# Modulation entries of a transformer stack: from GpSimd and TensorE columns to VectorE row sums in the weight ring

### Which function is being tuned?

```python
cond = jax.nn.silu(c)                        # 1 x 1024
for i in range(2):
    mod = cond @ ada_w[i] + ada_b[i]         # ada_w[i]: 1024 x 6144
    sh1, sc1, g1, sh2, sc2, g2 = jnp.split(mod, 6, axis=-1)
    h = modulate(rmsnorm(x, norm_g[i, 0]), sh1, sc1)
    x = x + g1 * mixer(h)                    # i = 0: attention, i = 1: state space
    h = modulate(rmsnorm(x, norm_g[i, 1]), sh2, sc2)
    x = x + g2 * ffn(h)                      # i = 0: feed-forward, i = 1: experts
```

### What does the change do?

The weights of the twenty later groups are stored transposed on the host, so that a tile of 128 rows by 1024 holds all weights of 128 entries. These tiles are put in the weight ring, four a group, between the tiles of the blocks; VectorE multiplies each by the condition, which lies as a row on all partitions, and sums every row in the same instruction (`dot_dve`). The GpSimd loads and sums and TensorE's column matmuls are left out. The norm at the start moves ahead of the first weight splits on VectorE, which are now done two at a time, and the attention block's output projection is interleaved with the last heads, with other banks.

```diff
     def load(self, s):
             if old.kind == "w":
                 s.wait_ge(*self.c.lo.val(old.m))
+            elif old.kind == "dot":
+                s.wait_ge(*self.c.dv.val(old.label))
...
     def low(self, v, times=1):
-        for t in self.cut[self.n_lo:self.n_lo + times]:
+        while times and self.n_low < len(self.tiles):
+            t = self.tiles[self.n_low]
+            self.n_low += 1
+            if t.kind == "dot":
+                v.wait_ge(*self.landed(t))
+                self.dot(v, t, self.slot(t))
+            if t.kind != "w":
+                continue
+            times -= 1
...
+    def dot_dve(self, v, x, w):
+        dv, o = self.c.dv, x.label[1]
+        v.wait_ge(*self.c.ac.val("crow"))
+        v.e.scalar_tensor_tensor(out=w, in0=w, scalar=1.0, in1=self.crow, op0=ALU.mult, op1=ALU.mult,
+                                 accum_out=self.acols[:, o:o + 1]).then_inc(*v.up(dv, x.label))
+        if o % 4 == 3:
+            v.wait_ge(*v.tail)
+            v.wait_ge(self.s_small, 16 * 9)
+            a = self.acols[:, o - 3:o + 1]
+            v.e.tensor_tensor(a, a, self.gw["ada_b"][:, o - 3:o + 1], ALU.add).then_inc(*v.up(dv, ("col", o // 4)))
...
-    def ada_gp(self, g, n):
...
-                g.e.tensor_tensor(w, w, cb, ALU.mult).then_inc(*g.up(K.c.gp))
-                g.wait_ge(*g.tail)
-                g.e.tensor_tensor(acc, acc, w, ALU.add).then_inc(*g.up(K.c.gp))
...
     # Start.act
+        a.e.dma_start(K.crow, bcast(K.A["c_row"], D)).then_inc(K.s_cond, 16)
...
+        a.e.activation(K.crow, K.crow, ACT.Silu).then_inc(*a.up(K.c.ac, "crow"))
...
     # Mla.tiles: 24 tiles among those of the attention block
+        out += [wo[i] for i in (0, 1, 4, 5, 2, 3, 6, 7)]
+        dots = {4: 1, 5: 1, 6: 1, 7: 1, 22: 1, 23: 1} | {m: 2 for m in range(13, 22)}
+        rest = sum((self.K.dot_tiles(n) for n in (4, 5, 8, 9, 6, 7)), [])
...
     # Mla.slot_pe, slot_act, slot_dve: the output projection beside the last heads
-        if h in self.COL:
-            K.col_pe(t, self.COL[h])
+        if h >= 14:
+            self.wo_pe(t, (h - 14) // 2, [h % 2 * 2])
...
+        if h >= 15:
+            self.K.W.hi(a)
...
+        if h >= 15:
+            self.K.W.low(v)
...
     # Mla.dve
-        K.W.low(v, NSPLIT)
-        self.start.norm_dve(v)
+        self.start.scale_dve(v)
+        self.start.shift_dve(v)
+        K.W.low(v, 2)
         for key, b, tt, k0, hi, lo in self.x_pieces():
             K.parts_dve(v, key, b, hi, lo)
+        K.W.low(v, 2)
...
     # Ffn.steps: four tiles a step in the first feed-forward
+            up, dots = self.up_tiles(j), self.K.dot_tiles(10 + j) if self.first else []
+            if j and dots:
+                up = sum(([d, x] for d, x in zip(dots, up)), [])
+            else:
+                up += dots
...
-            if self.first and j in FFN_COL:
-                K.col_pe(t, FFN_COL[j])
...
     # Mamba.tiles: 12 tiles among the last of z
+        z, dots = gemm_tiles("z", w, 8, 0, 2048), sum((self.K.dot_tiles(n) for n in (21, 22, 23)), [])
...
+                + z[:4] + sum(([d, x] for d, x in zip(dots, z[4:])), []))
```

More of the change, by code:

```diff
@@ L205, in __init__ @@
             t.n = n
-        self.nraw, self.nsplit = len(sems), parts.shape[1]
+        self.nraw, self.nsplit, self.dot = len(sems), parts.shape[1], None
         self.rewind()
     def rewind(self):
-        self.n_hi = self.n_lo = self.n_pe = self.n_sp = 0
+        self.n_hi = self.n_lo = self.n_low = self.n_pe = self.n_sp = 0
     def shaped(self, x, t):
@@ L336, in __init__ @@
         self.ARR = view("arenar", "arena", ARENA, F32R)
-        self.ada_ring = self.AR[:, 14336:16384].rearrange("p (s n) -> p s n", s=2)
+        self.crow = self.AR[:, 19456:20480]
         self.sm = view("small", "small", 1760)
@@ L347, in __init__ @@
         self.spare_sems = [sem(f"spare{i}_landed") for i in range(2)]
-        self.ada_sems = [sem(f"ada{i}_landed") for i in range(2)]
         self.row_sems = [sem(f"{q}_row{i}_landed") for q in ("scalar", "pool") for i in range(2)]
@@ L564, in split_dve, with dot_tiles @@
         self.W.low(v, v_n - 2 if tail else v_n)
[L568 to L586, removed]
+    def dot_tiles(self, n):
+        return [Tile(("dot", 4 * n + j), self.A["ada_wT"][(4 * n + j) * P:(4 * n + j + 1) * P, :], (D,), "dot")
+                for j in range(4)]
+    def dot_dve(self, v, x, w):
[8 more added lines that the diff above has]
+            v.e.tensor_tensor(a, a, self.gw["ada_b"][:, o - 3:o + 1], ALU.add).then_inc(*v.up(dv, ("col", o // 4)))
     def rows_pe(self, t, i, half, part, banks):
@@ L591, in rows_pe @@
             b, o = self.c.bk[banks[h]], 24 * (2 * i + half) + 8 * part + 4 * h
-            t.wait_ge(*self.c.bk[COL_BANK[o // 4]].out.val(("col", o // 4)))
+            t.wait_ge(*self.c.dv.val(("col", o // 4)))
             t.wait_ge(*b.turn(("rows", i, half, part, h)))
@@ L618, in gated_dve @@
         v.e.tensor_tensor(x, x, scratch, ALU.add).then_inc(*v.up(dv, (name, "X", c, tt)))
[L622 to L627, removed]
 class Start:
@@ L717, in act @@
         K = self.K
+        a.e.dma_start(K.crow, bcast(K.A["c_row"], D)).then_inc(K.s_cond, 16)
         a.e.dma_start(K.cst[:, :], K.A["consts"]).then_inc(K.s_in, 16)
         a.e.dma_start(K.X[:, :, :], K.A["x"].rearrange("a (t p) d -> p (a t) d", p=P)).then_inc(K.s_in, 16)
-        a.wait_ge(K.s_cond, 32)
+        a.wait_ge(K.s_cond, 48)
         a.e.activation(K.condT, K.condT, ACT.Silu).then_inc(*a.up(K.c.ac, "cond"))
+        a.e.activation(K.crow, K.crow, ACT.Silu).then_inc(*a.up(K.c.ac, "crow"))
         K.row_load(a, 0, bcast(K.A["norm_g"][0, 0], D))
@@ L734, in dve, with scale_dve @@
             K.stats_dve(v, "n0", tt)
-    def norm_dve(self, v):
+    def scale_dve(self, v):
         K, c, dv = self.K, self.K.c, self.K.c.dv
@@ L748, in norm_dve, with shift_dve @@
                                          in1=K.mod[:, 1, cs], op0=ALU.mult, op1=ALU.mult).then_inc(*v.up(dv))
+    def shift_dve(self, v):
+        K, c, dv = self.K, self.K.c, self.K.c.dv
         v.wait_ge(*v.tail)
@@ L878, in __init__ @@
         self.rtmp, self.scratch = R["rtmp"], R["scratch"]
-        W = K.AR[:, 18432:19968]
+        W = K.AR[:, 14336:15872]
         self.junk = W[:, 0:512]
@@ L903, in tiles @@
             out += ukv + uq if g else uq + ukv
-        return out + gemm_tiles("wo", A["mla_w_out"][0], 8, 0, 1024)
+        wo = gemm_tiles("wo", A["mla_w_out"][0], 8, 0, 1024)
+        out += [wo[i] for i in (0, 1, 4, 5, 2, 3, 6, 7)]
+        dots = {4: 1, 5: 1, 6: 1, 7: 1, 22: 1, 23: 1} | {m: 2 for m in range(13, 22)}
+        rest = sum((self.K.dot_tiles(n) for n in (4, 5, 8, 9, 6, 7)), [])
+        every = []
+        for m, x in enumerate(out):
+            every += [rest.pop(0) for _ in range(dots.get(m, 0))] + [x]
+        assert not rest
+        return every
     def x_pieces(self):
@@ L1070, in heads_ready @@
         t.wait_ge(*self.K.c.bk[6].out.val("krT"))
-    COL = {3: 4, 5: 5, 8: 6, 11: 7, 14: 8}
     def slot_pe(self, t, h):
-        K = self.K
         if h < 16 and h % 4 == 0:
@@ L1106, in slot_dve @@
             self.att.values_dve(v, h - 2)
-        if h in self.COL:
-            self.K.col_dve(v, self.COL[h])
         if h in (12, 13):
             self.O_dve(v, h - 12, 0)
+        if h >= 15:
+            self.K.W.low(v)
     def O_piece(self, tt, k0):
-        b = ((0, 2), (1, 7))[tt][k0 // 4]
+        b = ((0, 3), (1, 4))[tt][k0 // 4]
         return (("mo", "T", tt, k0), b, *(d[:, k0:k0 + 4, tt * P:(tt + 1) * P] for d in self.K.hT))
@@ L1126, in O_dve, with wo_pe @@
         self.K.parts_dve(v, *self.O_piece(tt, k0))
[L1128 to L1133, removed]
-    def wo_banks(self, i):
-        return (0, 1) if i == 0 else (5, 6)
+    def wo_banks(self, i):
+        return (0, 1) if i == 0 else (2, 7)
+    def wo_pe(self, t, i, ks):
+        K, c = self.K, self.K.c
+        loads = [(k0, *K.W.take(t, ("wo", 512 * i, k0))) for k0 in ks]
+        for tt in range(2):
+            b = c.bk[self.wo_banks(i)[tt]]
+            for k0, m, (h, l) in loads:
+                key, bo, *_ = self.O_piece(tt, k0 // 4 * 4)
+                t.wait_ge(*c.bk[bo].out.val(key))
+                if k0 == 0:
+                    t.wait_ge(*b.turn(("wo", 512 * i, tt)))
+                for j in range(2):
+                    x = mm3(t.e, b.t[:, :], K.hT_lhs(k0 + j, tt), (h[:, j, :], l[:, j, :]), k0 + j == 0, k0 + j == 7)
+                keys = [("w", m)] if tt else []
+                if k0 == 6:
+                    keys.append(("wo", 512 * i, tt))
+                if keys:
+                    x.then_inc(*t.up(c.pe, *keys))
     def pe(self, t):
@@ L1168, in pe @@
             self.O_pe(t, tt, 4)
[L1169 to L1177, removed]
+        K.rows_pe(t, 0, 0, 2, (5, 6))
+        for k0 in (4, 6):
+            self.wo_pe(t, 0, [k0])
+        K.rows_pe(t, 0, 1, 1, (3, 4))
+        K.rows_pe(t, 0, 1, 0, (5, 6))
```

(36 more changed lines are left out.)

### Where does the old version spend its time?

The page is one execution under the profiler, slowest core; times in us unless marked ns, Lnnn a source line. Parts: engine busy times, 40 slices in busy tenths (PEclk is TensorE's granted clock), DMA queues, the critical chain, the costliest instruction groups (busy, mean ns, idle before and its releaser), DMA issues.

```text
span 3092.4 us, 39323 instructions
## 1 busy us (share of the span) xinstructions
PE 2737.4 (89%) x15544; PEld 2380.5 (77%) x15544; DVE 2028.6 (66%) x2701; ACT 1550.9 (50%) x2238; POOL 435.8 (14%) x280
## 2 busy tenths in 40 slices
PE   4765777799879999999999699899899898898998
PEld 1654777697668888888888598787799898787898
DVE  3557665677769889888989555465455555465455
ACT  1422222245447778777777344356344444355444
POOL 5188688701100000000000000000000000000000
PEclk8866888889889999999999899899899999899899
DMA  7344666444249999999999465433466565433463
GB/s 270 95 129 131 188 202 200 152 138 151 80 128 356 338 352 360 338 338 341 363 347 353 134 182 171 144 96 116 122 185 185 158 183 157 138 95 112 138 186 117
DMA packets 349456, 615.84 MB, mean 199 GB/s; under 512 B 20689, under 2 KB 174865, under 8 KB 349265
## 3 DMA queue, kind: packets, MB, share of 16 engines
q1 hardware_dynamic: 334882, 561.40, 54.8%
q0 software_dynamic: 13392, 47.94, 5.3%
q10 hardware_dynamic: 992, 3.92, 0.3%
HBM read 612.13 MB, written 1.05 MB: 198 GB/s over the span
## 4 chain that ended last, share of the span: by engine, by line
PE 78%; DVE 14%; ACT 4%; issue 2%; DMA 1%; POOL 1%; SPq 0%; DVEq 0%; ACTq 0%; POOLq 0%
PE pb L276 23%; PE pb L277 22%; PE pb L278 22%; PE pb L282 7%; DVE parts L250 5%; ACT parts L243 2%; PE pb L399 2%; DVE hTl L412 1%; PE pb L2131 1%; DMA raw<-in_w_in 1%; PE pb L2588 1%; DVE xn L485 1%; POOL arena L690 0%; DMA raw<-in_ada_w 0%; DVE xn L500 0%
## 5 line engine op out<-in xcount | busy, mean ns | idle before, releaser
L250 DVE TENSOR_TENSOR parts<-raw,parts 128x1024 fp32r<-128x1024 f32 (+2 forms) x1051 | 1351.6, 1298 | 800.1 <-ACT parts L243 761.7
L243 ACT ACTIVATE parts<-raw 128x1024 fp32r<-128x1024 f32 (+2 forms) x1051 | 1103.1, 1054 | 1012.9 <-PE pb L278 943.2
L276 PE MATMUL pb<-parts,arenar 128*128 128x512 f32 (+2 forms) x1696 | 665.9, 393 | 6.8 <-DVE arenar L412 4.4
L277 PE MATMUL pb<-parts,arenar 128*128 128x512 f32 (+2 forms) x1696 | 648.5, 382 | 0.0
L278 PE MATMUL pb<-parts,arenar 128*128 128x512 f32 (+2 forms) x1696 | 648.4, 382 | 0.0
L276 PE MATMUL pb<-hTh,parts 128*128 128x256 f32 x1952 | 572.2, 293 | 70.7 <-DVE small L585 55.7
L277 PE MATMUL pb<-hTl,parts 128*128 128x256 f32 x1952 | 569.2, 292 | 0.0
L278 PE MATMUL pb<-hTh,parts 128*128 128x256 f32 x1952 | 568.9, 291 | 0.0
L276 PEld LDWEIGHTS pb<-hTh,parts 128*128 128x128 f32 x1952 | 393.2, 201 | 74.5 <-DVE parts L250 48.2
L277 PEld LDWEIGHTS pb<-hTl,parts 128*128 128x128 f32 x1952 | 392.9, 201 | 1.4
L278 PEld LDWEIGHTS pb<-hTh,parts 128*128 128x128 f32 x1952 | 392.1, 201 | 0.0
(11 more groups left out here) (278 smaller groups left out, 2441.1 us busy)
## 6 DMA issues: line engine op xcount, KB each, us to landing
raw<-in_moe_w_gate SPq DMA_DIRECT2D x176, 512.0 KB, 5.1
raw<-in_moe_w_up SPq DMA_DIRECT2D x176, 512.0 KB, 5.1
raw<-in_moe_w_down SPq DMA_DIRECT2D x176, 512.0 KB, 5.3
raw<-in_ffn_wg SPq DMA_DIRECT2D x88, 512.0 KB, 4.2
raw<-in_ffn_wu SPq DMA_DIRECT2D x88, 512.0 KB, 3.7
raw<-in_ffn_wd SPq DMA_DIRECT2D x88, 512.0 KB, 4.3
arena<-in_ada_w POOLq DMA_DIRECT2D x80, 512.0 KB, 4.2
raw<-in_w_in SPq DMA_DIRECT2D x72, 512.0 KB, 3.6
```

The source lines that it names most:

```text
L243: a.e.activation(self.part(t, 0), self.slot(t), ACT.Copy).then_inc(*a.up(self.c.hi, t.m))
L250: v.e.tensor_tensor(self.part(t, 1), self.slot(t), self.part(t, 0).bitcast(F32), ALU.subtract).then_inc(*v.up(self.c.lo, t.m))
L276: e.matmul(o, a[0], b[0], start=start, stop=False, skip_group_check=True)
L277: e.matmul(o, a[0], b[1], start=False, stop=False, skip_group_check=True)
```

### How long did it take before?

| | before |
|---|---|
| median of three runs | 3094.73 us |
| the profiled execution's own time | 3094.22 us |
| its span | 3092.4 us |
| TensorE busy, matmuls | 2737.4 us (89%) |
| VectorE busy | 2028.6 us (66%) |
| ScalarE busy | 1550.9 us (50%) |
| GpSimd busy | 435.8 us (14%) |
| HBM read | 612.13 MB |

### Did it help?

Faster: a run takes 5.9% less time than it did.

The kernel takes 2910.75 us after the change (2907.4 to 2912.34, four runs), 0.9406 of the time before (95% interval 0.939 to 0.9423): 183 us less than the 3093.99 us that four runs of the kernel before gave in the median, where about 120 were forecast.

The account below looks back on a forecast made before the run. TensorE was taken to wait for VectorE's weight splits, stretched by GpSimd's additions, mostly in the first feed-forward. 3094.7 - 90 - 10 - 20 + 3 = 2978 us; predicted 2975, range 2940 to 3015.

Parts of the forecast that it names:

- the first feed-forward: First feed-forward: without GpSimd's additions VectorE's splits no longer hold TensorE back; 97 us over 11 steps, taken as 90 us shorter.
- the start: Start of the kernel: the norm no longer stands behind four weight splits, 9.23 us; about 10 us shorter.
- the attention block: Attention block: VectorE's work gets shorter, but 24 row sums, up to 36 us, come in; 20 us net shorter.
- the state-space block: State-space block: three groups of column work there may cost 3 us.
- 24 row sums, up to 36 us: Attention block: row sums added on VectorE, set against its shorter work to leave 20 us net gain.
- the four splits of 9.23 us: Start: weight splits that stood ahead of the norm on VectorE; moving the norm ahead of them gives about 10 us.
- A step: First feed-forward: one step falls from 26.3 us to TensorE's pace, about 17.5 us, eleven times.
- The way to 3125 us: Whole kernel: row sums waiting for tiles hold up splits; all 120 us on the path, only 90 back; slower given 0.04.
- the ring: First feed-forward: the weight ring carries ten tiles of 524 KB a step, 5.24 MB in 17.1 us or 307 GB/s.
- A row sum: VectorE: one bounded at 1.5 us from a 747 ns row for 512 columns; 6.0 us for four in a step.

### Why the prediction had the sign right and the size wrong

The forecast was 2975 us, in a range of 2940 to 3015, added up from four places: the first feed-forward 90 us shorter, the start 10, the attention block 20, the state-space block 3 longer. The kernel took 2910.75 us. The main cause of the 183 us is what the forecast named: GpSimd's arithmetic stretched VectorE's instructions, and TensorE waited for them. With nearly all of this arithmetic left out of the kernel before, and everything else as it was, the time fell from 3094.6 to 2984.6 us, 110 of the 183 us, and the weight split from 2280 to 1260 ns. That it was the arithmetic, and not a wait for its result, was shown by keeping it and letting nobody wait: TensorE got through 213 to 241 matmuls in 50 us of the first feed-forward while GpSimd worked, and through 316 when it had finished. And with useless GpSimd arithmetic beside the changed kernel, and nothing waiting for it, the time rose to 3133 us (one run).

The Trainium skill agrees on its page "SBUF — State Buffer", section "Who interferes with whom": a VectorE instruction with two SBUF inputs contends with a GpSimd instruction that reads SBUF. The traces bear it out: the split reads two tiles in SBUF, and it took 2280 ns beside GpSimd and 1222 without.

In the traces the gain divides into 28.3 us at the start (up to TensorE's first transposes of the normalised input), 48.1 in the attention block (up to the feed-forward's norm), 104.0 in the first feed-forward (up to its last additions to the residual) and 3.1 behind it.

**The attention block, forecast at 20 us, measured 48.** This is the step that failed most. The forecast set 24 row sums, up to 36 us, against the shorter VectorE work, as if they lay wholly on the path, and it had no term for the column matmuls that go. The shorter VectorE work alone was worth 27.6 us: with the arithmetic left out of the kernel before, the block took 182.1 us instead of 209.7. Set beside this kernel the changed one with its two new orders undone (four splits ahead of the norm, the output projection behind the last heads): it has the row sums and no column matmuls, and its block is another 17.7 us shorter (164.4 us). First the waits of VectorE's splits for ScalarE (total us, times, longest), the kernel without arithmetic (65 to 245 us) ahead of the other (63 to 226 us); then the windows of both (length, then busy us of TensorE, its weight loads, VectorE, ScalarE and GpSimd, the granted clock, the DMA's share and GB/s); then two groups of column work from the kernel without arithmetic:

```profile
DVE parts L250 <- ACT parts L243: 55.8, 22, 7.2
DVE parts L260 <- ACT parts L245: 24.9, 13, 4.1
...
65.00:245.00 180.00, 141.09 (x773) 127.95 (x771) 83.71 (x212) 68.45 (x165) 26.40 (x32) 0.83 0.43 137
63.00:226.00 163.00, 126.77 (x717) 113.53 (x715) 110.48 (x260) 68.30 (x165) 0.00 (x0) 0.84 0.45 148
...
L282 PE MATMUL pb<-cst,arena 128*128 128x1 f32 x56 | 9.4, 289 | 5.2 <-DVE arena L855 5.2
L282 PE MATMUL pb<-cst,small 128*128 128x128 f32 x48 | 8.9, 364 | 3.8 <-DVE small L585 3.8
```

The row sums take 24 x 1.30 = 31 us, about as much as VectorE's wait shrank (30.9 us), so most of them appear to have gone into time in which VectorE had waited. Not all did: some 11 of the 31 us lie on the chain of waits (6.6% of 164.4 us). The block became shorter all the same because TensorE had less to do, 126.8 us instead of 141.1, 9.4 us of that for the columns (56 instructions) and the rest spread over other matmuls. Its waiting fell little, from 38.9 to 36.2 us: the 3.8 us behind the columns' additions went, while the 5.2 us in front of the columns for the most part came back in front of other matmuls. The share of the columns was read from these traces and not isolated by a run. The output projection beside the last heads was worth the last 2.8 us.

**The start, forecast at 10 us, measured 28.** Only the order was counted, the four splits of 9.23 us ahead of the norm. With the old order put back into the changed kernel the start lost 11.0 us. That the number fits is partly luck: without GpSimd's arithmetic those four splits take only 4.62 us, and the order costs 11.0 even so. Ahead of them stand the landing of the first weights, 47.7 us from the start in the chain of waits, and ScalarE's work on them, while in the changed kernel the norm, which does not wait for these weights, is done at 51.6 us, when the old order only begins its splits. Another 15.4 us came from leaving the arithmetic out alone: the splits and the norm at the start were stretched too, and the forecast had no term for that (1.9 us remain).

**The first feed-forward, forecast at 90 us, measured 104.** A step was forecast to fall from 26.3 to 17.5 us and came to 16.9, TensorE's own pace. But the forecast put all of it down to stretched splits. The arithmetic was 63.4 us of the block. Another 22.8 us were the place of the column matmul: VectorE's addition behind it stood ahead of the next step's splits in program order, so that these began only when TensorE had finished the step. Moving the column matmul and its addition forward gave 24 us in the kernel before, and 23 on top of the kernel without arithmetic, so the two causes add. The last 17.8 us are read from the traces: TensorE's busy time in the block falls from 208.4 to 196.4 us, about 1 us for each of the eleven columns, and its idle time from 13.8 to 8.0, where the wait that goes is one of 4.9 us behind the column's addition in the first step, which has no down tiles to move it ahead of. The forecast came near because the change takes away all three causes at once.

**What was expected and did not matter.** The way to 3125 us, row sums that wait for their tiles and hold up the splits behind them, did not come: VectorE was never idle in front of a row sum, and the ring delivered 300 to 310 GB/s. A row sum was bounded at 1.5 us and took 1.30. The state-space block, forecast 3 us longer, was with the additions ahead of it 3.1 us shorter; no run looked into why.

### What carries over to other kernels?

An idle GpSimd does not make work put on it free: where VectorE's instructions read two operands from SBUF, count GpSimd's time against VectorE's, in every stage that the two overlap in, not only in the one where the profile shows it worst. Instructions added to an engine that mostly waits cost little as long as they fit into its waits (here 31 us of row sums went into a block that became shorter), so read its idle time before charging them in full. And look at what stands behind a small cross-engine step in the program order: it can hold back the large work queued after it, 24 us here.

### What did the runs show of the hardware?

With GpSimd working without a pause beside the changed kernel, two VectorE instructions over the same 512 columns were affected differently: a multiplication with one operand in PSUM (line 622) took 692 ns, as without GpSimd, and the addition right behind it with both in SBUF (line 624) took 1896 ns instead of 692. ScalarE's rounding was not touched: 1055 ns in the same run from 60 to 600 us, 1060 in the kernel after from 250 to 400 us. The Trainium skill's section "Who interferes with whom" ("SBUF — State Buffer") exempts VectorE instructions with at most one SBUF input (outside its 2-port modes), and ScalarE. These figures agree with both. Also unexpected was the size: a split next to back-to-back GpSimd instructions of 2975 ns took 2892 ns, about the time of one GpSimd instruction and 2.4 times its own 1222.
